# Tokens of an expert fetched from rows in DRAM by an indirect transfer, in a two-layer transformer block with a mixture of experts

**Profile.** One profiled execution on the slowest core, in us unless ns is written; L12 is line 12 of the kernel. 1 busy time (PEld: TensorE's weight loads), 2 busy tenths in 40 slices (PEclk: granted clock), 3 DMA queues, 4 the chain that ended last, 5 costly groups with the idle time before them and its releaser, 6 DMA issues.

```text
span 1474.3 us, 21722 instructions
## 1 busy us (share of the span) xinstructions
PE 1355.2 (92%) x8011; PEld 1114.6 (76%) x8012; DVE 783.1 (53%) x1135; ACT 681.2 (46%) x1008; POOL 176.8 (12%) x145
## 2 busy tenths in 40 slices
PE   5978999897999999999899888999999999999987
PEld 2756666675888888888685447998989889898976
DVE  1646464345333242332544444578788788786443
ACT  3446565434212122121435454477667667665332
POOL 0012222200311303113003330000000000000000
PEclk9989999999999999999899998599999999999997
DMA  9404344551232252422125642278888888888330
GB/s 364 158 29 157 137 161 145 175 140 50 93 111 68 69 139 86 114 65 80 42 86 172 225 166 97 94 275 304 314 313 308 310 315 307 302 312 288 122 114 31
DMA packets 119670, 251.99 MB, mean 171 GB/s; under 512 B 7969, under 2 KB 81953, under 8 KB 118561
## 3 DMA queue, kind: packets, MB, share of 16 engines
q1 hardware_dynamic: 119584, 250.81, 50.1%
HBM read 249.74 MB, written 1.05 MB: 170 GB/s over the span
## 4 chain that ended last, share of the span: by engine, by line
PE 71%; DVE 10%; DMA 9%; ACT 5%; issue 4%; POOL 0%; SPq 0%; ACTq 0%; DVEq 0%
PE bank L1594 68%; DMA ada_raw<-in_ada 4%; DMA m_raw<-in_moe 4%; DVE m_lo L1450 4%; ACT m_hi L977 2%; DMA first_w<-in_ada 1%; PE bank L1733 1%; DVE sq L1110 1%; DMA raw<-in_mla_w_dkv 1%; PE bank L1968 1%; PE bank L2049 1%; DVE h_lo L1103 1%; DVE mw_lo L1185 1%; ACT w_hi L630 0%; POOL gp L618 0%
## 5 line engine op out<-in xcount | busy, mean ns | idle before, releaser
L1450 DVE TENSOR_TENSOR m_lo<-m_raw,m_hi 128x1536 fp32r<-128x1536 f32 (+1 forms) x192 | 309.7, 1620 | 111.0 <-ACT m_hi L977 109.6
L977 ACT CAST m_hi<-m_raw 128x1536 fp32r<-128x1536 f32 (+1 forms) x192 | 263.4, 1374 | 142.3 <-DMA m_raw<-in_moe 81.4
L1594 PE MATMUL bank<-h_hi,w_hi 128*128 128x512 f32 (+1 forms) x544 | 214.5, 394 | 14.4 <-DVE h_lo L1103 11.8
L1594 PE MATMUL bank<-h_lo,w_hi 128*128 128x512 f32 (+1 forms) x544 | 210.5, 387 | 0.0
L1594 PE MATMUL bank<-h_hi,w_lo 128*128 128x512 f32 (+2 forms) x544 | 205.7, 385 | 0.0
L1594 PE MATMUL bank<-m_hi,xg_hi 128*128 128x384 f32 (+1 forms) x448 | 149.2, 333 | 4.2 <-issue 2.9
L1594 PE MATMUL bank<-m_hi,xg_lo 128*128 128x384 f32 (+1 forms) x448 | 145.7, 325 | 0.0
L1594 PE MATMUL bank<-m_lo,xg_hi 128*128 128x384 f32 (+1 forms) x448 | 145.6, 325 | 0.0
L1594 PEld LDWEIGHTS bank<-h_hi,w_hi 128*128 128x128 f32 x544 | 103.6, 190 | 43.7 <-issue 15.7
L1084 DVE TENSOR_TENSOR w_lo<-raw,w_hi 128x2048 fp32r<-128x2048 f32 (+4 forms) x49 | 112.6, 2302 | 44.8 <-ACT w_hi L851 33.4
L1594 PEld LDWEIGHTS bank<-h_lo,w_hi 128*128 128x128 f32 x544 | 103.8, 191 | 22.1 <-issue 0.7
(11 more groups left out here) (256 smaller groups left out, 2562.9 us busy)
## 6 DMA issues: line engine op xcount, KB each, us to landing
m_raw<-in_moe SPq DMA_DIRECT2D x144, 768.0 KB, 5.7
ada_raw<-in_ada SPq DMA_DIRECT2D x80, 512.0 KB, 4.7
m_raw<-in_moe SPq DMA_DIRECT2D x48, 512.0 KB, 3.4
raw<-in_ffn_w_gate_up SPq DMA_DIRECT2D x44, 512.0 KB, 4.7
first_w<-in_ada SPq DMA_DIRECT2D x8, 1024.0 KB, 16.2
mw_raw<-in_mla SPq DMA_DIRECT2D x8, 640.0 KB, 6.4
raw<-in_ffn_w_down SPq DMA_DIRECT2D x8, 576.0 KB, 4.5
raw<-in_ffn_w_down SPq DMA_DIRECT2D x12, 384.0 KB, 3.5
```

Source lines behind the costliest of these rows:

```text
L977: act.copy(m_hi[:, slot, 0:size], m_raw[:, slot, 0:size]).then_inc(mo["w_hi"], 1)
L1450: dve.tensor_tensor(m_lo[:, slot, 0:cut], m_raw[:, slot, 0:cut], m_hi[:, slot, 0:cut].bitcast(f32), ALU.subtract).then_inc(mo["w_lo"], 1)
L1594: return pe.matmul(out_, lhs, rhs, start=start, stop=stop, skip_group_check=True)
```

**Timings so far.**

| | before |
|---|---|
| median of three runs | 1475.05 us (1474.25 to 1478.42) |
| the profiled execution's own time | 1476.12 us |
| its span | 1474.3 us |
| TensorE matmul busy | 1355.2 us, 92% |
| VectorE, ScalarE, GpSimd busy | 783.1, 681.2, 176.8 us |
| DMA | 251.99 MB, mean 171 GB/s |
| mean granted TensorE clock | 0.959 |

**Computes.**

```python
def _swiglu(t, w_gate_up, w_down):
    gu = t @ w_gate_up
    f = w_down.shape[0]
    return (jax.nn.silu(gu[..., :f]) * gu[..., f:]) @ w_down

def _moe(t, router_w, router_b, w_gate_up, w_down):
    logits = (t @ router_w).astype(jnp.float32) + router_b.astype(jnp.float32)
    top_v, top_i = lax.top_k(logits, TOP_K)
    gates = jax.nn.softmax(top_v, axis=-1)
    combine = jnp.sum(jax.nn.one_hot(top_i, N_EXPERTS, dtype=jnp.float32) * gates[..., None], axis=-2)
    y = jnp.zeros_like(t)
    for e in range(N_EXPERTS):
        y = y + combine[:, e:e + 1].astype(t.dtype) * _swiglu(t, w_gate_up[e], w_down[e])
    return y
```

**Change tried.** The tokens are turned once as sums (high and low matmuls into one bank), copied to `tok`, and written to a DRAM buffer `h_tok` of 256 rows of 4 KB. The number of the token in each slot comes from a product of `pick` with the token numbers: for expert 0 by itself, for the others beside the slot weights. GpSimd fetches the 128 rows of an expert with an indirect transfer into one buffer `xg_tok`, issued once the gather of the expert before has read it. The gather is eight transposes of `xg_tok` into two banks; ScalarE copies these to `xg_hi`, and VectorE subtracts to get `xg_lo`. The turning of the tokens' high and low parts stands within the loop of the router's logits altogether, where half of it stood behind it before.

```diff
 
-        tok_hi = place("tok_hi", [P, 2, D], f32r, at=ring1)
-        tok_lo = place("tok_lo", [P, 2, D], f32r, at=ring1 + 2 * D * 4)
+        tok = place("tok", [P, 2, D], at=ring1)
...
         y_lo = place("y_lo", [P, 2, D], f32r)
-        comb = place("comb", [P, 2, NEXP])
+        comb_tok = place("comb_tok", [P, 2, NEXP, 2])
+        comb = comb_tok[:, :, :, 0]
...
@@ -619,6 +621,15 @@
                                    ALU.mult).then_inc(g["normed"], 1)
 
 
+            pool.wait_ge(s_htok, 16 * 2)
+            for e in range(NEXP):
+                pool.wait_ge(mo["slot_tok"], 2 if e else 1)
+                if e:
+                    pool.wait_ge(mo["gathered"], 2 * e)
+                pool.indirect_dma_start(xg_tok[:, :], None, h_tok, bass.IndirectOffsetOnAxis(slot_tok[:, e:e + 1], 0))\
+                    .then_inc(mo["tok_in"], 16)
+
+
...
                 for k in range(k0, k1):
-                    low, tt, c0, bank = TOKENS[k]
+                    tt, c0, bank = TOKENS[k]
                     act.wait_ge(mo["tok_turned"], k + 1)
-                    act.copy((tok_hi, tok_lo)[low][:, tt, c0 * P:(c0 + 4) * P], B[bank][:, :]).then_inc(mo["tok"], 1)
+                    act.copy(tok[:, tt, c0 * P:(c0 + 4) * P], B[bank][:, :]).then_inc(mo["tok"], 1)
+                act.wait_ge(mo["tok"], k1)
+                cs = slice(c0 * P, (c0 + 4) * P)
+                act.dma_start(h_tok.rearrange("(t p) d -> p t d", p=P)[:, :, cs], tok[:, :, cs]).then_inc(s_htok, 16)
 
             for kc in range(KC):
...
@@ -992,17 +1006,16 @@
                 if kc == 5:
                     tokens(0, 2)
             m_split(0, 1)
-            tokens(2, 6)
+            tokens(2, 4)
             act.wait_ge(s_rt, 3)
             act.activation(gate[:, :, 1:2], gate[:, :, 0:1], ACT.Exp).then_inc(s_gx, 1)
-            tokens(6, 8)
             act.wait_ge(*normed("n12", "lo", KC))
 
             def xg_copy(done, j):
 
-                _, dst, kc = GATHERS[j]
                 act.wait_ge(mo["gathered"], done + (j + 1))
-                act.copy(dst[:, kc:kc + 4, :], B[j][:, :].rearrange("p (k n) -> p k n", k=4)).then_inc(mo["xg"], 1)
+                act.copy(xg_hi[:, 4 * j:4 * j + 4, :], B[2 + j][:, :].rearrange("p (k n) -> p k n", k=4))\
+                   .then_inc(mo["xg"], 1)
 
...
                         m_silu(e, UP_DONE.index(s), first, is_wide)
                     if s - 1 in turned_by:
                         m_hid_hi(e, turned_by.index(s - 1), is_wide)
-                    if 0 <= s - 1 - GATHER_AT < 4 and not last:
-                        xg_copy(e * 4 + 4, s - 1 - GATHER_AT)
+                    if 0 <= s - 1 - GATHER_AT < 2 and not last:
+                        xg_copy(e * 2 + 2, s - 1 - GATHER_AT)
                     if s == MI - 1:
...
@@ -1456,6 +1469,15 @@
                         dve.tensor_scalar(pick[:, e, TL + t * P:TL + (t + 1) * P], iota[:, :],
                                           slot_no[:, t, e:e + 1], None, ALU.is_equal).then_inc(mo["pick"], 1)
 
+            for t in range(2):
+                dve.tensor_copy(comb_tok[:, t, :, 1], token[:, t:t + 1].to_broadcast([P, NEXP])).then_inc(mo["tok_id"], 1)
+
+            def xg_low(done, j):
+
+                dve.wait_ge(mo["xg"], done + (j + 1))
+                dve.tensor_tensor(xg_lo[:, 4 * j:4 * j + 4, :], B[2 + j][:, :].rearrange("p (k n) -> p k n", k=4),
+                                  xg_hi[:, 4 * j:4 * j + 4, :].bitcast(f32), ALU.subtract).then_inc(mo["xg_lo"], 1)
+
             m_low(0, 0)
             dve.wait_ge(s_lgp, 1)
...
             dve.wait_ge(s_sel, 7)
             picks(0, 1)
+            dve.wait_ge(mo["placed"], 1)
+            dve.tensor_copy(slot_tok[:, 0:1], B[6][:, 0:1]).then_inc(mo["slot_tok"], 1)
             m_low(0, 2)
...
             picks(1, NEXP)
+            for j in range(2):
+                xg_low(0, j)
...
                         dve.wait_ge(mo["weighed"], 1)
-                        dve.tensor_copy(slot_w[:, :], B[7][:, 0:NEXP]).then_inc(mo["slot_w"], 1)
+                        weights = B[7][:, 0:2 * NEXP].rearrange("p (e w) -> p e w", w=2)
+                        dve.tensor_copy(slot_tok[:, 1:NEXP], weights[:, 1:NEXP, 1]).then_inc(mo["slot_tok"], 1)
+                        dve.tensor_copy(slot_w[:, :], weights[:, :, 0]).then_inc(mo["slot_w"], 1)
                     if s in UP_DONE:
                         m_hid(e, UP_DONE.index(s), first, is_wide)
                     if s - 1 in turned_by:
                         m_hid_lo(e, turned_by.index(s - 1), is_wide)
+                    if 0 <= s - 1 - GATHER_AT < 2 and not last:
+                        xg_low(e * 2 + 2, s - 1 - GATHER_AT)
...
 
             pe.wait_ge(s_rwlo, 1)
 
-            def turn_tokens(k, kc):
-                low, tt, c0, bank = TOKENS[k]
-                last = pe.transpose(B[bank][:, (kc - c0) * P:(kc - c0 + 1) * P],
-                                    (h_hi, h_lo)[low][:, kc, tt * P:(tt + 1) * P].bitcast(f32), ident[:, :])
-                if kc == c0 + 3:
-                    last.then_inc(mo["tok_turned"], 1)
-
             for kc in range(KC):
                 chunk_wait("n12", kc, 1)
                 for t in range(2):
@@ -2059,32 +2082,28 @@
                                  rw_hi[:, kc, :], rw_lo[:, kc, :], kc == 0, kc == KC - 1)
                 if kc == KC - 1:
                     last.then_inc(s_lgp, 1)
-                for k in range(2):
-                    turn_tokens(2 * (kc // 4) + k, kc)
-            for k in (4, 5):
-                for kc in range(4):
-                    turn_tokens(k, kc)
+                for tt, c0, bank in TOKENS[2 * (kc // 4):2 * (kc // 4) + 2]:
+                    out_, ts = B[bank][:, (kc - c0) * P:(kc - c0 + 1) * P], slice(tt * P, (tt + 1) * P)
+                    mm(out_, h_hi[:, kc, ts], ident_r[:, :], True, False)
+                    last = mm(out_, h_lo[:, kc, ts], ident_r[:, :], False, True)
+                    if kc == c0 + 3:
+                        last.then_inc(mo["tok_turned"], 1)
             pe.wait_ge(s_sel, 5)
-            pe.wait_ge(s_const, 16 * 10)
+            pe.wait_ge(s_const, 16 * 11)
             mm(B[0][:, 2 * NEXP:3 * NEXP], tri[:, :], sel[:, 0, :], True, True)
             mm(B[0][:, 3 * NEXP:4 * NEXP], tri[:, :], sel[:, 1, :], True, False)
             mm(B[0][:, 3 * NEXP:4 * NEXP], ones[:, :], sel[:, 0, :], False, True)
             mm(B[0][:, 4 * NEXP:5 * NEXP], ones[:, :], sel[:, 0, :], True, False)
             mm(B[0][:, 4 * NEXP:5 * NEXP], ones[:, :], sel[:, 1, :], False, True).then_inc(mo["rank"], 1)
-            for k in (6, 7):
-                pe.wait_ge(mo["tok"], k - 5)
-                for kc in range(4, KC):
-                    turn_tokens(k, kc)
 
             def gather(e):
 
-                for j, (src, _, c0) in enumerate(GATHERS):
-                    for kc in range(4):
-                        for t in range(2):
-                            last = mm(B[j][:, kc * P:(kc + 1) * P], src[:, t, (c0 + kc) * P:(c0 + kc + 1) * P],
-                                      pick[:, e, TL + t * P:TL + (t + 1) * P] if isinstance(e, int) else
-                                      pick[:, bass.ds(e, 1), TL + t * P:TL + (t + 1) * P], t == 0, t == 1)
-                    last.then_inc(mo["gathered"], 1)
+                pe.wait_ge(mo["tok_in"], e * 16 + 16)
+                for kc in range(KC):
+                    last = pe.transpose(B[2 + kc // 4][:, kc % 4 * P:(kc % 4 + 1) * P], xg_tok[:, kc * P:(kc + 1) * P],
+                                        ident[:, :])
+                    if kc % 4 == 3:
+                        last.then_inc(mo["gathered"], 1)
 
             def scatter(e):
...
                     for t in range(2):
-                        last = mm(B[7][:, i:i + 1], pick[:, i, TL + t * P:TL + (t + 1) * P].bitcast(f32),
-                                  comb[:, t, i:i + 1], t == 0, t == 1)
+                        last = mm(B[7][:, 2 * i:2 * i + 2], pick[:, i, TL + t * P:TL + (t + 1) * P].bitcast(f32),
+                                  comb_tok[:, t, i, :], t == 0, t == 1)
...
                 for s, (kind, g, k) in enumerate(M_ITEMS):
                     if s in (0, 2):
-                        pe.wait_ge(mo["xg"], e * 4 + (4 if is_wide else 2 + s))
+                        pe.wait_ge(mo["xg_lo"], e * 2 + (2 if is_wide or s else 1))
                     pe.wait_ge(mo["w_lo"], e * MI + (M_SLOTS + s + 1))
...
 
+            pe.wait_ge(mo["tok"], 4)
+            pe.wait_ge(mo["pick"], 2)
+            for t in range(2):
+                last = mm(B[6][:, 0:1], pick[:, 0, TL + t * P:TL + (t + 1) * P].bitcast(f32), token[:, t:t + 1],
+                          t == 0, t == 1)
+            last.then_inc(mo["placed"], 1)
             pe.wait_ge(mo["fits"], 1)
-            pe.wait_ge(mo["tok"], 8)
-            pe.wait_ge(mo["pick"], 2)
             gather(0)
             expert(0, True, False)
...
```

(26 more changed lines are left out.)

**Effect.** Change in run time: +0.84%.

| | before | after |
|---|---|---|
| median (20 runs each) | 1475.28 us (1466.94 to 1486.63) | 1487.47 us (1479.69 to 1498.25) |
| ratio to before, 95% interval | | 1.0084 [1.0065, 1.0103] |
| the profiled execution's own time, its span | 1476.12, 1474.3 us | 1484.90, 1483.1 us |
| TensorE, VectorE, ScalarE busy | 1355.2, 783.1, 681.2 us | 1338.2, 792.6, 670.4 us |
| DMA | 251.99 MB | 257.22 MB |

The kernel became 12 us slower, although TensorE was 17 us less busy.

A forecast was written before the change was run, and what follows sets the result against it. The prediction took the kernel as held in turn by three things, among them TensorE and the weight transfers. From 1475 us, minus 8 for shorter gathers and plus 3 at the start, it forecast 1470 us, between 1459 and 1482 us.

The forecast's parts named there:

- A gather of 3.6 us becomes 0.9 us on TensorE: Each gather's 32 one-hot matmuls, 3.6 us on TensorE's path, become eight transposes taking a quarter, 0.9 us.
- Of the 2.7 us saved per gather 1.1 us arrives, 8 us in all: Steady expert stage, seven gathers: at most 19 us saved, of which 1.1 us per gather, 8 us in all, arrives.
- Every fetch costs 1.7 us of transfer time where the transfers set the pace: Steady stage: each fetch adds 0.52 MB beside 17.43 MB, 1.7 us at 311 GB/s, 12 us over seven if transfers set the pace.
- The start costs 3 us net: Before the first expert: added matmuls and exposed fetch, less a shorter first gather, net plus 3 us.
- 14 more matmuls ahead of the logits: At the start, 14 more matmuls before the router's logits, about 3 us at half clock.
- The exposed fetch: At the start, the fetch for the first expert is exposed, put at 5 us.
- the first gather with its copies shrinks by about 5 us: At the start, the first gather with its copies, 937.43 to 945.36, shrinks by about 5 us.
- The strongest way to the other side: Weight transfers set the pace throughout, shorter gathers only make TensorE wait longer: 1485 us; slower given 0.25.
- fetches less filled holes: In the slower case, seven fetches cost 12 us, less some 5 us of transfer holes filled by shorter gathers.

**Why the prediction was wrong.**

The forecast was 1470 us, faster; the kernel took 1487.47 us, 12.2 us slower than before. The main cause of the measured outcome is the start of the expert stage: from the router's first product to expert 0's first product the profiled executions show 27.7 us before and 39.8 us after, 12.1 us more. Every trace of either start shows the same within half a microsecond. Nothing came in against it: the time saved in the gathers was worth next to nothing, since in that stage the ring of weight slots sets the pace, each slot going round from transfer to split to the next transfer. Of the 17.5 us between forecast and result some 9 are the start and the other 8 a gain that didn't come.

- *A gather of 3.6 us becomes 0.9 us on TensorE.* Right: eight transposes took 1.04 us.
- *Of the 2.7 us saved per gather 1.1 us arrives, 8 us in all.* This step failed. When the kernel before was given gathers of 8 matmuls in the place of 32, with nothing else changed, it gained 2.2 us in all (0.9986 [0.9967, 1.0005]), and the changed kernel lost only 4.3 us when its transposes were done four times over. The forecast read a chain of waits, 29 of 70 us in one piece on TensorE, as if TensorE were a good part of the limit. It was a near tie: one expert needs an estimated 52.5 us of TensorE (49.8 measured with transposes, and 2.7 for the longer gather), and the ring of weight slots 56 us. With half of the weights' bytes loaded the changed kernel ran at 49.8 us an expert and took 1452.14 us, 35.3 us less. The busy rows beforehand, TensorE 53.45 of 56 us and a DMA share of 0.88, didn't tell the two apart; leaving out the work did.
- *Every fetch costs 1.7 us of transfer time where the transfers set the pace.* Not borne out: with seven of the eight fetches left out the ratio was 1.0084 [1.0050, 1.0118], as with all of them, which leaves room for 6 us but not for 12. The 311 GB/s weren't a ceiling: with the fetches 318 GB/s moved. With VectorE's two more subtractions per expert left out the ratio was 1.0074 [1.0050, 1.0098], 2.2 us by the medians and not told from zero.
- *The start costs 3 us net.* This term was mis-sized most: it measured 12.1 us in the profiled executions. Its first piece, 14 more matmuls ahead of the logits, was put at 3 us (14 at 1.94 us for eight are 3.4) and measured 3.6. The exposed fetch was put at 5 us and took 5.0; with the slot numbers, which had no price, the first gather began 5.7 us later behind the one-hot matrix than before. The step that failed is the forecast that the first gather with its copies shrinks by about 5 us: from its first matmul to the first product of expert 0 it grew, from 7.9 to 10.7 us. With VectorE's order mended it was 4.7 us, so it shrank by 3.3, and the fetch in the place of the gather cost 2.1 us net. What was left out is the order of VectorE's program: the subtraction for the first tokens stood behind a weight split that waited for ScalarE, and ScalarE was itself waiting for the fetched tokens; behind that came the gates and 14 one-hot matrices. VectorE sat idle for 9.85 us during the fetch, the transposes and ScalarE's copies, and then did all this while TensorE waited, 8.78 us. With the two subtractions moved ahead of that work and nothing else changed, the kernel took 1480.58 us, 6.9 us less (2 to 12 by the intervals), and the stretch from the one-hot matrix to the first product fell from 18.4 to 12.0 us.
- *The strongest way to the other side: the transfers set the pace throughout, 1485 us.* The time came out 2.5 us above it, in part by luck. Its first half, a gather whose saving is only waited away, is what the runs showed. But its sum was another: it had 7 us for fetches less filled holes, where the fetches cost nothing measurable, and 3 us for the start, which cost 12.

On the fetch, the Trainium skill, "DMA: Bandwidth & Descriptors", section "Anatomy of one DMA — SWDGE (gpsimd) path", fits a transfer issued by GpSimd as about 2.0 us plus its bytes over 436 GB/s. That gives an estimate of 3.2 us for 0.52 MB; the trace shows more, 5.0 us from GpSimd's issue at 936.56 us to the first transpose at 941.59, and 7.9 us from issue to landing as the median of all eight.

What stays open: the changed kernel's mean granted clock is lower (median of its runs 0.949, for 0.956 of the kernel before beside the variants). How much of the few microseconds between the variants is this wasn't separated. In the trace with the subtractions moved forward, expert 0 ran at 0.85 of the full clock, for 0.93 before the move, and 5.1 of the 6.4 us were lost again by the gather of expert 1; the gain is in the median of 12 runs, and no trace shows where it arrives. Nor was it tried to turn the tokens behind the logits again, which by the profile would give back up to 3.6 us, or to shorten the splits in the ring.

**What to carry to other kernels.**

A transfer that takes the place of work on an engine is exposed once, at the first use: list what each engine, in its program order, has to do between the fetch and the first use, and put what doesn't need the fetched data into the wait and the rest behind the first use. Where two resources need 52 and 56 us of one period (here TensorE and the ring of weight slots), a chain of waits that runs through the smaller one says little; cut that one's work in a copy of the kernel first, whatever the result is then, and see whether the time moves.

**What the runs showed of the hardware.**

- Seven indirect fetches of 128 rows of 4 KB beside a stream of weights took nothing from it that could be measured (318 GB/s with them, and a ratio of 1.0084 with and without). In the changed kernel's trace five of its eight fetches held GpSimd for 0.94 us, the longest for 2.10 us, and the eight landed in 4.9 to 9.2 us.
- A stall of TensorE was followed by the lower of its two clocks, 1.2 in the place of 2.4 GHz, so that a wait costs more than itself. The busy table of the kernel before: TensorE waits 2.48 us for a split weight and is busy 1.53 of 4 us, and then its granted clock is 0.50 for 2 us, in which a matmul of 512 columns shows 0.63 us where it is 0.39 later.

```profile
1097.00:1099.00 2.00, 0.69 (x6) 0.48 (x5) 0.65 (x1) 1.54 (x2) 0.00 (x0) 1.00 1.00 399
1099.00:1101.00 2.00, 0.84 (x3) 0.74 (x4) 1.83 (x2) 1.85 (x3) 0.00 (x0) 0.95 0.91 378
1101.00:1103.00 2.00, 2.00 (x6) 1.52 (x6) 2.00 (x3) 1.97 (x3) 0.00 (x0) 0.50 0.90 320
```

The Trainium skill, "TensorE: Matmul & The Clock Gate", section "HAM oscillation — how this bites in real kernels", tells of a kernel whose matmuls for one tile are shorter than the wait for the next transfer, and which starts each next tile at half clock. Here it is a split that is waited for; this trace agrees on the clock, with 0.50 after the stall and 1.00 in a steady 56 us of the kernel with half of the weights' bytes, where TensorE doesn't stall.
